# Delta rule of a hybrid decoder layer: one cyclic order per engine over two chunks instead of an order per half turn, with some products issued in alternation

## The edit

Every engine gets one cyclic list of steps for a whole turn, in which each step names its chunk (.a or .b) and by how many turns it runs ahead (+) or behind (-); the engine goes through the list once per turn, and steps whose turn does not exist, or which a light turn does not need, are left out. Steps joined by "|" are mixed: their waits all come first, and then their matmuls are issued in alternation, the one with fewer columns sent so far first. All waits are computed from the lists, an engine waits for each reader of a buffer before it writes it, and the semaphores of the side work are joined. Products, tiles, ring banks and the quarters that each matmul uses are as they were. The core of the diff:

```diff
-PE_HALF = [("AabT Z32 RH+ X32 AakT D2 RH AqbT Z64 Vt X64t D4 U w D8 S X4 Y+ Y AqkT centred ss squares").split(),
-           ("AabT Z32 RH+ X32 AakT D2 RH AqbT Z64 kinv X64t D4 U Vt D8 S X4 spread Y+ Y bonus AqkT g").split()]
-DVE_HALF = ["Dt D O X32 Xt32 AakT AqbT Dt2 X64t Dt4 X2 hat_b Dt8 X3 L Sadd X4 Xt S AqkT sg".split(),
-            "Dt D O X32 Xt32 inv AakT AqbT Dt2 kkn X64t Dt4 X2 b Dt8 X3 hat_b y_inv Sadd X4 Xt S y_scale y_bonus y_gate bonus AqkT".split()]
-ACT_HALF = ["Z32 Bt D2 RH Z64 Kt th D4 U Vt wt D8 kk2 at Y decays e y_centre nrm y_root".split(),
-            "Z32 Bt D2 RH Z64 Kt D4 U Vt D8 Y bb g".split()]
-WITH_STATE, OPENED = ["RH", "U", "S", "Y"], ["RH", "Y"]
-
...
+PE_TURN = ("Yv.a-- D2.a- Z64.b-- g- Y.a-- RHv.b-- w a RH.b-- D4.a- X64t.b-- Yv.b-- AabT.b- U.b-- D8.a- Y.b--|AqbT.b- centred-- D2.b- S.b-- ss X4.a- "
+           "squares-- D4.b- Z32.a- Vt.a-|Vt.b- X32.a- D8.b- AqbT.a- RHv.a- Z64.a- spread-- kinv X4.b- RH.a- X64t.a-|AqkT.b- Z32.b-|AakT.b- U.a- "
+           "AqkT.a-|AabT.a bonus S.a- X32.b-|AakT.a ")
+DVE_TURN = ("Xt32.a- Dt8.b- AqbT.a- X3.b- S.b-- X4.b- kkn X64t.a- b hat_b.a Xt.b- AqkT.b- hat_b.b AakT.b- y_scale-- O.a Dt.a AqkT.a- D.a X32.b- y_bonus-- "
+           "Sadd.a- AakT.a Xt32.b- y_gate-- Dt2.a bonus S.a- X64t.b- Dt4.a X2.a Dt.b D.b O.b Dt8.a X3.a AqbT.b Dt2.b sg+ ld+ L+ X4.a Xt.a Sadd.b- X2.b "
+           "Dt4.b nmax+ inv+ X32.a y_inv- ")
+ACT_TURN = ("at+ sx+ U.b- D8.a Y.b- y_centre- D2.b Bt.b nrm+ D4.b Z32.a y_root- Vt.a bb- Vt.b decays D8.b Z64.a e2+ e3+ RH.a kk2++ U.a Z32.b Kt.b Bt.a+ "
+           "th++ D2.a+ g+ Kt.a+ Z64.b wt++ Y.a RH.b D4.a+ ")
+POOL_TURN = ("X.b kT.b t+ kp+ rk+ aT.a+ kT.a+ X.a+ aT.b+ rT.b+ rT.a+ ")
+
+WIDE = ["AabT", "AakT", "D4", "D8"]
+TWO_TERMS = ["S", "Y"]
+OPENING = {"RHv": "RH", "Yv": "Y"}
+STATE_ONLY = ["AqbT", "AqkT", "Yv", "Y", "rT", "rk", "sg", "bonus", "sx", "bb", "g"]
+FINISH = ["centred", "squares", "spread", "y_centre", "y_root", "y_inv", "y_scale", "y_bonus", "y_gate"]
 NBANK = 6
...
+LAST_READ = {"AabT": ("act", "Bt"), "AakT": ("act", "Kt"), "D4": ("dve", "X2"), "D8": ("dve", "X3"), "S": ("dve", "Sadd")}
+LAST_READ |= {n: ("act", n) for n in ("D2", "Z32", "Z64", "Vt", "RH", "U", "Y")} | {n: ("dve", n) for n in ("AqbT", "AqkT", "X4", "X32", "X64t")}
...
+def parsed(order):
+    groups = []
+    for word in order.split():
+        group = []
+        for step in word.split("|"):
+            name, _, chunk = step.rstrip("+-").partition(".")
+            group.append((name, {"": None, "a": 0, "b": 1}[chunk], step.count("+") - step.count("-")))
+        groups.append(group)
+    return groups
+def is_full(t):
+    return t >= FULL
+def exists(t, q):
+    return FIRST <= t < NB or (t == SAMPLES and not q)
+def runs(name, t, q):
+    if name in FINISH:
+        return FULL <= t <= SAMPLES
+    return exists(t, q) and (is_full(t) or name not in STATE_ONLY)
+def walk(order):
+    for i in range(FIRST - 2, NB + 3):
+        for group in order:
+            steps = [(name, i + shift, q) for name, q, shift in group if runs(name, i + shift, q)]
+            if steps:
+                yield steps
+def in_turn(products):
+    left, sent = [n for n, _ in products], [c for _, c in products]
+    while any(left):
+        i = min((i for i in range(len(left)) if left[i]), key=lambda i: sent[i])
+        left[i] -= 1
+        sent[i] += products[i][1]
+        yield i
+def size_of(name):
+    return (2 if name in TWO_TERMS else 1) * HP * len(HALF), 2 * C if name in WIDE else C
+def counted(order, signal):
+    reached, value = {}, {}
+    for steps in walk(order):
+        sent = list(in_turn([size_of(name) for name, _, _ in steps]))
+        for i in sorted(range(len(steps)), key=lambda i: len(sent) - sent[::-1].index(i)):
+            name, t, q = steps[i]
+            by = signal(name), q
+            reached[by] = reached.get(by, 0) + 1
+            value[name, t, q] = reached[by]
+    return value
...
+                    if name == "aT":
+                        after("act", "e3", t)
+                        after("dve", "kkn", t)
+                        for reader in ("AabT", "AakT", "RH"):
+                            after("pe", reader, t - 1, q)
...
+                def wait_bank_free(t, q, name):
+                    before = TURN_OF[name, t, q] - NBANK
+                    if before >= 0:
+                        used, tu, qu = USES[before]
+                        after(*LAST_READ[used], tu, qu)
...
+                                if n == len(terms) - 1 and j == HP - 1 and h == HALF[-1]:
+                                    last.then_inc(done, 1)
+                                yield
...
+                def together(steps):
+                    products = [of_ring(*step) for step in steps]
+                    for x in products:
+                        next(x)
+                    for i in in_turn([size_of(name) for name, _, _ in steps]):
+                        next(products[i])
+                    for x in products:
+                        next(x, None)
+                for steps in walk(ORDER["pe"]):
+                    name, t, q = steps[0]
+                    if q is not None:
+                        together(steps)
+                    elif name in FINISH:
+                        finish(name, t)
+                    else:
+                        prepare(name, t)
+                        prepare(name, t)
```

More of the change, by code:

```diff
@@ L1473 @@
[L1473 to L1485, removed]
@@ L1507, in delta_rule @@
+VALUE = {engine: counted(ORDER[engine], SIGNAL[engine]) for engine in ORDER}
 def delta_rule(nc, ins, outs, scratch, home, u, yb, early, stored):
@@ L1566, in delta_rule @@
-        act_out = [e.sem(f"act_out{q}") for q in range(Q)]
-        post_pe, post_act, post_dve = e.sem("post_pe"), e.sem("post_act"), e.sem("post_dve")
+        prep_dve, prep_act, prep_pe, prep_pool = e.sem("prep_dve"), e.sem("prep_act"), e.sem("prep_pe"), e.sem("prep_pool")
+        kept, opened = e.sem("kept"), [e.sem(f"opened{q}") for q in range(Q)]
+        mm, dve_out, act_out, hats_dve, hats_pool, x_pool = [
+            [e.sem(f"{n}{q}") for q in range(Q)] for n in ("mm", "dve_out", "act_out", "hats_dve", "hats_pool", "x_pool")]
@@ L1607, in schedule, with signal, waits_of, until @@
[L1607 to L1615, removed]
+            return t == SAMPLES
+        def signal(engine, name, q):
+            if name == "decays":
+                return kept
+            return PREP[engine] if q is None else SEM[engine][SIGNAL[engine](name)][q]
+        def waits_of(eng):
+            had = {}
+            def until(sem, value):
+                if had.get(sem.name, 0) < value:
+                    had[sem.name] = value
+                    eng.wait_ge(sem, value)
+            def after(engine, name, t, q=None):
+                if (name, t, q) in VALUE[engine]:
+                    until(signal(engine, name, q), VALUE[engine][name, t, q])
+            return until, after
@@ L1664, in chunk_before, with result @@
             return (t, 0) if q else (t - 1, 1)
[L1666 to L1692, removed]
+        USES = [(OPENING.get(name, name), t, q) for steps in walk(ORDER["pe"]) for name, t, q in steps if q is not None and name not in OPENING.values()]
+        TURN_OF = {use: i for i, use in enumerate(USES)}
+        SIDE_USES = [[(name, t) for steps in walk(ORDER["pe"]) for name, t, q in steps if q is None and i in SIDES[name]] for i in range(len(side))]
+        def result(t, q, name):
+            n = size_of(name)[1]
+            return ring[:, TURN_OF[name, t, q] % NBANK, 0:HP * n].rearrange("p (j c) -> p j c", c=n)
         with nc.Block() as block:
@@ L1697, in _ @@
                 src = scratch["zr"].rearrange("z p t -> p z t")
+                until, after = waits_of(sp)
                 def load(t):
[L1701 to L1709, removed]
+                    after("pe", "a", t - 2)
+                    for name in ("th", "sx", "kk2"):
+                        after("act", name, t - 2)
+                    for name in ("kkn", "bonus"):
+                        after("dve", name, t - 2)
+                    for name in ("kp", "rk"):
+                        after("pool", name, t - 2)
+                    for q in range(Q):
+                        after("pe", "Vt", t - 2, q)
+                        after("pool", "rT", t - 2, q)
                     first, last = (0, ZT) if is_full(t) else (4, ZT - 1)
@@ L1803, in _ @@
-                pool.wait_ge(setup, NSET)
-                keys(FIRST)
-                hats(FIRST, 0)
-                for t in range(NB):
-                    turn(t)
-                first_inverse(SAMPLES, 0)
+                    after("dve", "D", t, q)
+                    after("pe", "Z64", t - 1, q)
+                    after("dve", "Xt32", t - 1, q)
+                    pool.tensor_tensor(m["X"], m["Dp"], mask(ID), ALU.add).then_inc(x_pool[q], 1)
+                    after("pool", "X", t, q)
@@ L1809, in _ @@
```

(226 more changed lines are left out.)

729 lines of the change are left out of this document (238 added, 491 removed).

## The computation

```python
def step(S, inp):
    r_t, w_t, k_t, v_t, kk_t, a_t = inp
    sa = jnp.einsum('bhvk,bhk->bhv', S, -kk_t)
    S = (S * w_t[:, :, None, :] + sa[..., None] * (kk_t * a_t)[:, :, None, :]
         + v_t[..., None] * k_t[:, :, None, :])
    return S, jnp.einsum('bhvk,bhk->bhv', S, r_t)

s_last, y = lax.scan(step, s0, (tm(r4), tm(w4), tm(k4), tm(v4), tm(kk), tm(a4)))
y = ((y - mu) * lax.rsqrt(var + GN_EPS)).reshape(bsz, seq_len, D_RWKV) * lnx_g + lnx_b
bonus = jnp.sum(r4 * k4 * r_k, axis=-1, keepdims=True) * v4
y = (y + bonus.reshape(bsz, seq_len, D_RWKV)) * g
```

## Where the time went without the edit

| what | value |
|---|---|
| time, median of 3 | 1200.5 us (1197.67 to 1203.48) |
| span of the profiled execution, slowest of 8 cores | 1199.6 us (cores from 1188.2 to 1199.6 us) |
| PE busy, whole span | 1069.3 us (89%) |
| DVE busy | 774.0 us (65%) |
| ACT busy | 546.8 us (46%) |
| POOL busy | 364.4 us (30%) |
| delta rule's ring products | first 458.1 us, last 918.2 us |

### Its profile

One profiled execution on the slowest core, in us unless ns is written; L12 is line 12 of the kernel. 1 busy time (PEld: TensorE's weight loads), 2 busy tenths in 40 slices (PEclk: granted clock), 3 DMA queues, 4 the chain that ended last, 5 costly groups with the idle time before them and its releaser, 6 DMA issues. The chain is left out here.

```text
span 1199.6 us, 33742 instructions; the slowest of 8 cores (1188.2 to 1199.6 us)
## 1 busy us (share of the span) xinstructions
PE 1069.3 (89%) x14354; PEld 1025.5 (85%) x14354; DVE 774.0 (65%) x1544; ACT 546.8 (46%) x1121; POOL 364.4 (30%) x524
## 2 busy tenths in 40 slices
PE   5899799999998376988899998998987899999996
PEld 5899799999987266888888888888986899999996
DVE  5677867844558825766676766775664578886553
ACT  5243333235633245555655566555443444444352
POOL 0002589801964003232232232433132023331000
PEclk9899899999998687999999999999999899999998
DMA  7725552645533610121200100111000635556631
GB/s 200 217 72 121 146 167 85 139 135 149 120 94 73 152 48 2 42 72 44 70 23 22 43 22 24 34 34 34 19 3 13 235 134 182 186 174 195 194 108 37
DMA packets 124966, 115.84 MB, mean 97 GB/s; under 512 B 30464, under 2 KB 111488, under 8 KB 124800
## 3 DMA queue, kind: packets, MB, share of 16 engines
q1 hardware_dynamic: 124816, 113.68, 33.3%
HBM read 95.77 MB, written 16.71 MB: 94 GB/s over the span
## 5 line engine op out<-in xcount | busy, mean ns | idle before, releaser
L1015 PE MATMUL in_pp<-in_x_hi,in_w_hi 128*128 128x416 f32 (+1 forms) x352 | 132.6, 377 | 29.5 <-DVE in_w_lo L815 29.5
L1016 PE MATMUL in_pp<-in_x_lo,in_w_hi 128*128 128x416 f32 (+1 forms) x352 | 126.0, 358 | 0.0
L1017 PE MATMUL in_pp<-in_x_hi,in_w_lo 128*128 128x416 f32 (+1 forms) x352 | 125.9, 358 | 0.0
L2201 PE MATMUL rw_ring<-rw_XD,rw_Dpt 64*64 64x128 f32 (+1 forms) x1584 | 94.5, 257 | 20.4 <-DVE rw_XD L1922 18.3
L2062 ACT COPY rw_XD<-rw_ring 128x256 f32<-128x256 f32 x132 | 48.8, 369 | 124.2 <-PE rw_ring L2201 120.7
L2201 PEld LDWEIGHTS rw_ring<-rw_XD,rw_Dpt 64*64 64x64 f32 x1584 | 75.8, 134 | 29.1 <-DVE rw_XD L1922 16.3
L1015 PEld LDWEIGHTS in_pp<-in_x_hi,in_w_hi 128*128 128x128 f32 x352 | 69.1, 196 | 34.2 <-DVE in_w_lo L815 20.9
L1894 DVE STREAM_TRANSPOSE rw_Dpt<-rw_XD 128x256 f32<-128x256 f32 x99 | 43.8, 443 | 77.7 <-ACT rw_XD L2062 77.7
L742 ACT ACTIVATE home_zo<-in_zrow,in_rest 128x416 f32<-128x416 f32 (+1 forms) x50 | 31.8, 636 | 135.8 <-issue 82.1
L815 DVE TENSOR_TENSOR in_w_lo<-home_raw,in_w_hi 128x1024 fp32r<-128x1024 f32 x38 | 55.1, 1450 | 48.4 <-ACT in_w_hi L709 47.8
L1376 PE MATMUL tail_bank<-tail_xn_hi,tail_w_hi 128*128 128x264 f32 (+1 forms) x272 | 78.8, 290 | 0.0
(11 more groups left out here) (442 smaller groups left out, 3201.4 us busy)
## 6 DMA issues: line engine op xcount, KB each, us to landing
home_raw<-in_w_in SPq DMA_DIRECT2D x38, 512.0 KB, 5.0
early_raw<-in_w_gate SPq DMA_DIRECT2D x15, 512.0 KB, 3.8
early_raw<-in_w_val SPq DMA_DIRECT2D x15, 512.0 KB, 3.4
scratch_zr<-home_zo SPq DMA_DIRECT2D x36, 208.0 KB, 2.6
home_raw<-in_w_down SPq DMA_DIRECT2D x8, 512.0 KB, 3.6
early_raw<-in_w_down SPq DMA_DIRECT2D x8, 512.0 KB, 4.0
home_raw<-scratch_zr SPq DMA_DIRECT2D x7, 576.0 KB, 5.1
home_raw<-in_w_gate SPq DMA_DIRECT2D x7, 512.0 KB, 3.7
```

Source lines behind the costliest of these rows:

```text
L1015: pe.matmul(out, wh[:, k, :], of_slot(xh, x, k), start=(k == 0), stop=False)
L1016: pe.matmul(out, wh[:, k, :], of_slot(xl, x, k), start=False, stop=False)
L1017: mm = pe.matmul(out, wl[:, k, :], of_slot(xh, x, k), start=False, stop=(k == KD - 1))
L2201: last = pe.matmul(out[h, j, :], l[h, j], by, start=alone or (opens and n == 0 and j == 0), stop=alone or (closes and n == len(terms) - 1 ...
```

## Expected

The prediction took TensorE, the busiest engine, to bound the delta rule, which lies wholly on the path. Light turns save 30 us, full turns 8, the deeper pipeline costs some 3: 35 us in sum, giving 1165 us, range 1140 to 1195.

## Measured

Faster: a run takes 3.6% less time than it did.

The changed kernel takes 1161.8 us (median of 4, 1149.07 to 1178.8) against 1201.99 us before (median of 4): ratio 0.9639, 95% interval 0.9565 to 0.9714. It is faster by 3.6%. Measured again later, in six executions beside eleven of before, it took 1150.1 us against 1203.4 (ratio 0.9549, 0.9506 to 0.9591). The first median is the higher one because in three of its four executions some pairs of cores had a lower granted clock than the rest (0.944 or less against 0.96 or more), and the slowest core sets the time. The span of the profiled execution, which had no such core, is 1147.3 us, 52.3 less than before.

What follows compares the result with a forecast made beforehand.

Steps and rivals of the forecast that it cites:

- The direction and its reason: Delta rule: faster (chance 0.84), as two to four products between nearly every dependent pair close most of TensorE's gaps.
- The step on mixing: Delta rule, three mixed steps per light turn, six per full: each 0.4 us longer, 1.2 us in a light turn.
- The strongest way to the other side: Delta rule: mixed steps cost 2.7 us instead of 1.3, eating the gain, ending near 1210 us; chance of slower 0.09.
- the deeper pipeline: Delta rule: filling and draining it costs some 3 us.
- The gaps left: Light turns of the delta rule: 0.6 us of TensorE gaps remain, of 4.1 us before.
- The full turns and the end: Delta rule: each full turn saves 3 us, times 2.5 is 8 us; fill and drain cost some 3 us.
- the light turns: Delta rule: each light turn saves 2.3 us, times 13 is 30 us.

## Afterwards

### Why the prediction was right, and where it was too small

It forecast 1165 us with a range of 1140 to 1195 and a faster kernel; 1161.8 us was measured, and 1150.1 beside 1203.4 in a later measurement. The direction and its reason were right. The size was not: the sum forecast a gain of 35 us, and the traces show 52. That 1161.8 lies so near to 1165 is luck, as the first median is raised by cores at a lower granted clock.

**The main cause.** TensorE issues the same products with fewer gaps, because the new lists put enough other work between a product and the one that needs its copied result. An undisturbed light turn fell from 25.10 to 22.23 us, for products that need 21.0 in both kernels. The waits of TensorE show which gaps went. These are waits from 455 to 925 us, of the kernel before (code lines L2201 and L2150) and of the new one (L2185): the total in us, how many times, and the longest.

```profile
PE rw_ring L2201 <- DVE rw_XD L1922: 18.3, 50, 1.3
PE rw_side L2150 <- ACT rw_p_a L2013: 8.6, 14, 0.7
PE rw_ring L2201 <- ACT rw_XD L2062: 6.8, 14, 0.5
...
PE rw_ring L2185 <- DVE rw_XD L1918: 1.1, 3, 0.6
```

The first three, waits for results of VectorE and ScalarE, cost 33.7 us before. In the new kernel the first of them comes to 1.1 us, and the other two are no longer among the waits of 0.8 us or more. With the old order on all four engines and all of the new code kept, the kernel took 1202.0 us beside 1202.6 of before, ratio 0.9994 (0.9974 to 1.0014): nothing is left of the gain. Going the other way, moving one product (D8 of chunk a) two places earlier in TensorE's new list raised the light turn to 24.40 us and the kernel to 1183.2 us, ratio 0.9838 to before.

For one pair the change can be followed in rows. The old order had 1.8 us of products (D4 and two of 64 columns) to cover a chain of 2.31 us from D4 to D8, and TensorE stood idle ahead of D8:

```profile
731.94 1.04 PE L2201 MATMUL rw_ring<-rw_XD,rw_Dpt 64*64 64x128 f32 x16
...
734.25 1.09 PE L2201 MATMUL rw_ring<-rw_XD,rw_Dpt 64*64 64x128 f32 x16 [0.27 <-DVE rw_XD L1922]
```

In the new order D8 of chunk a starts 2.78 us after D4, behind one ScalarE copy and three VectorE steps, and 2.7 us of products stand there. So this chain did not become shorter; it became longer by a VectorE step, and is covered. What each engine's list gives by itself was not measured.

The Trainium skill, page Perfetto Trace Analysis, section Optimizing Tensor Performance, says that independent groups of matmuls should rotate through PSUM banks so that emptying one overlaps the next group. The trace agrees: ScalarE copies D4 at 712.75 us while TensorE works on X64t (from 712.53) and AabT (from 713.00). Here rotation alone was not enough: both kernels rotate through six banks, and 2.9 us per light turn hung on how many products stand between dependents.

**The step on mixing missed.** The prediction took 0.4 us for every mixed step (two products issued in alternation), 1.2 us in a light turn, on the argument that neighbours on the same quarter of TensorE would not run beside each other. A mixed step of a product of 64 columns and one of 128 takes 1.35 us in the trace, and 1.34 with the two issued one after the other. With no mixing at all the light turn is 22.18 instead of 22.2 us, and the kernel 1147.5 us beside 1150.1, a difference within the noise. A full turn with its six mixed steps takes 0.5 us more than unmixed, under 0.1 a step. The strongest way to the other side, a mixed step of twice its products (2.7 us), was thus further off still. Its own terms would also have led to some 1217 us and not to 1210: 4 us against gaps of 3.5 in a light turn, 8 against 5.5 in a full one, and 3 for the deeper pipeline. The Trainium skill, page TensorE: Matmul & The Clock Gate, section Part 3, The mechanism, says that TensorE pulls a weight load ahead of matmuls in flight when it goes to other rows of the array. The trace agrees: where the program alternates X64t and AqkT one matmul at a time, the weight loads of both halves of X64t (from 773.37) stand ahead of the first of AqkT (773.49). The same section says that matmuls start and end in the order of the program. The records differ, and they decide here: both halves of X64t start (from 773.43) before the first half of AqkT (773.54), so the two quarters stay busy side by side. No run here shows how far ahead this reaches.

**The gaps left were underestimated.** The prediction left 0.6 us of gaps in a light turn; 22.23 less 21.0 is 1.2 us. What remains is small and spread out: 0.2 us ahead of AabT, which waits for VectorE's hat_b in nearly every light turn, and some 0.05 to 0.3 us at X32, Z64 and around the state. The two misses partly cancel: 2.3 us a light turn were forecast (4.1 less 1.2 less 0.6), and 2.87 came in an undisturbed one. Over the light turns 30 us were forecast, and 31.5 came from turn 0 to turn 12. That these are so close is luck as well: a cost that did not exist, gaps twice as large as assumed, and five turns of 23.1 to 24.5 us that the sum did not have.

**The full turns and the end were mis-sized.** This is most of the missing 17 us. The prediction gave the full turns 3 us each, 8 in all, and took 3 us off for a deeper pipeline. From turn 12 to the sample 17.5 us came: 0.7 to turn 13, then 4.6 (36.8 to 32.2) and 5.1 (35.7 to 30.6), and in the last step, from turn 15 to the sample, 7.1 (30.7 to 23.5), where a cost was expected. At the front no cost shows either: the first state update stands at 478.1 to 481.1 us in three traces of the new kernel, and at 480.6 before. One part of the 17.5 us is seen directly. Before, TensorE stood idle 1.81 us and 1.27 us in two full turns ahead of the side product ss, which the list put right behind the centring of the output rows, until ScalarE had taken the centred rows from their bank and squared them:

```profile
837.63 1.78 PE L2150 MATMUL rw_side<-rw_p_kk,home_x 64*64 64x128 f32 x16 [1.81 <-ACT rw_ysq L2082]
```

Now D2 and S of chunk b, 1.4 us of products, stand between the two, and ss starts without a wait (796.85 right behind 796.38). How the rest of the 17.5 us divides between the normalisation and the other distances was not taken apart.

**What the median hides.** The profiled executions differ by 52.3 us, the first medians by 40 and the later ones by 53. In six of the first eight executions of the new kernel one or more pairs of cores had a lower granted clock, 0.944 or less, and all six took 1158 us or more. In one that was profiled, the granted clock in the tail was 0.87 on the two late cores against 0.97 to 0.98 on the other six, with 0.98 to 0.99 on all in the delta rule. In the later measurement six executions of the new kernel had none, while three of seven of the unmixed kernel and three of eleven of the kernel before had some. As far as these runs tell, a core's clock in the tail is not a property of the new lists; what lowers it stays open.

### What to carry to other kernels

When the busiest engine depends on copies by other engines, count for each dependent pair how much independent work stands between them and compare it with the whole chain, the other engines' own queued work included; here the gaps made up 4.1 of 25.1 us in a light turn, and the order alone gave 2.9 of them back. Busy time hides this, as the draining of a matmul counts as busy (a product that shows 0.66 us starts 0.46 us ahead of the next): TensorE showed 91% where its products needed 84% (21.0 of 25.1 us). Before moving a product, list both the pair that it shortens and the pairs for which it was the filler, since one move of two places opened two gaps, 1.4 and 0.8 us.

### What the runs showed of the hardware that was not expected

Alternating two independent products matmul by matmul on the same two quarters cost nothing in light turns (1.35 against 1.34 us), and the trace shows how. In the mixed step X64t.a|AqkT.b the program issues one matmul of each in turn. The timeline of the new kernel has them in another order, PE and its weight loads (PEld):

```profile
773.37 0.25 PEld L2185 LDWEIGHTS rw_ring<-rw_Xt,rw_Dpt 64*64 64x64 f32 x4
773.43 0.33 PE L2185 MATMUL rw_ring<-rw_Xt,rw_Dpt 64*64 64x64 f32 x4
773.49 0.25 PEld L2185 LDWEIGHTS rw_ring<-rw_rT,rw_kT 64*64 64x64 f32 x4
773.54 0.33 PE L2185 MATMUL rw_ring<-rw_rT,rw_kT 64*64 64x64 f32 x4
773.61 0.25 PEld L2185 LDWEIGHTS rw_ring<-rw_Xt,rw_Dpt 64*64 64x64 f32 x4
773.66 0.33 PE L2185 MATMUL rw_ring<-rw_Xt,rw_Dpt 64*64 64x64 f32 x4
```

A matmul shows as two instructions, so runs of four are two matmuls of one product, one for each half, where the program has one and then the other product's. By the records, the second half's matmul started ahead of the other product's first half, which stands before it in the program, and each pair of matmuls takes 0.115 us (773.43 to 773.66 for four). That is the rate of unmixed products (0.465 us for eight). The Trainium skill, page TensorEngine Tiling (Array Packing), section Key Properties, says that tiles work independently and can load weights and multiply in parallel. The trace agrees: the weight load of 773.49 runs while the matmuls of 773.43 are in flight.

Two cores of a die can run one stage at a lower granted clock than the other six, 0.87 against 0.97 to 0.98, with no loss in the stage before it. In the profiled execution that showed it, the slowest core ended at 1162.1 us where the last of the undisturbed six ended at 1144.6.
